# A feed-forward block's second product: its order on TensorE, the release of its weight panels, and who makes their high halves

## The chip, the cores and the metric

The kernel runs on one core of a Trainium2 chip. The metric is the device time of one execution in microseconds, lower is better. The core's engines are TensorE (PE in the profile; its weight loads are PEld), VectorE (DVE), ScalarE (ACT), GpSimd (POOL) and SyncE (SP). Each runs its own instruction stream in order; they wait for each other through semaphores.

## What is computed

One inference step of a two-layer decoder trunk in fp32, for a prompt of 1024 tokens and 8 x 4 sample tokens that share all weights. Layer 0 mixes tokens with a Conformer convolution module, layer 1 with an mLSTM. Each layer ends in a feed-forward net, which is what this change is about:

```python
for i in range(DEPTH):                     # DEPTH = 2
    mix = conv_module(x) if i % 2 == 0 else mlstm_layer(x)
    x = layer_norm(DN_ALPHA * x + mix)
    hid = square(relu(x @ ffn_w1[i]))      # 1024 -> 4096
    x = layer_norm(DN_ALPHA * x + hid @ ffn_w2[i])   # 4096 -> 1024
```

## The kernel before

**Layout.** The 1056 tokens are the columns, in three chunks of CW = 352; the features are the rows, 128 to a tile. X holds the residual stream (8 tiles of 128x1056), AH and AL its split for products.

**Split products.** An fp32 value is taken as a high half (rounded to the type fp32r) and a low half (the rest). A product of weights and data is three matmuls, high x high, high x low and low x high: lines 416 to 418 in `product`, lines 792 to 794 in `seven`. So weights need a high half WH (one copy) and a low half WL (one subtraction, RAW minus WH), and data need HH and HL (hidden units), or TH and TL (combinations of hidden units).

**Panels.** Weights come in panels of 128x1024 elements. SP loads them into RAW (two slots); the halves go to WH and WL (four slots each). Three counters order this: `w_raw` (loaded), `w_split` (low half done, PE may read; SP may load the RAW slot again), `w_free` (PE is done with a slot; raised by `free_panels`, two panels at a time, in which PE first waits for the count of finished products).

**A feed-forward net** is FB = 8 blocks of 512 hidden units: a first one (`first`), six in a hardware loop, and a last one (`last`). Every block has two phases.

- *Hidden phase.* 12 products of 24 matmuls each (4 tiles of 128 units in two pairs u, 3 chunks). For each, ACT takes relu out of PSUM to SGF (line 910), DVE squares it to HR (line 970), ACT squares it to HH (line 913), and DVE makes the low half HL = HR - HH (`low`, line 936). After chunk 1 of a tile pair, `combine` forms the sums and differences that the seven-product scheme wants (lines 944 to 949), and their high and low halves.
- *Output phase.* For groups g = 0 to 3 (256 output features each), chunks 0 and 1 together with two tile pairs form a 2x2 block product, done with seven products instead of eight: M1 to M7, 6 matmuls each (`seven`). Chunk 2 is done plainly: P0 and P1, 12 matmuls each. A block has so 4 x 66 = 264 output matmuls. The order on PE in a group is M1, M2, M5, P0, M6, M3, M7, P1, M4 (`TURN`, and the calls at the end of `ffn_pe`). M1, M6, M7 and M4 of a group go through one PSUM bank (`xbank`, two banks in turn), each on top of what is there, and after each DVE adds the bank to a tile of X (`add`, line 1003), so that the next of them waits for that add (`added`). M2 has a bank, M5 and M3 share one, P0 and P1 have one each.

**The last block** uses plain products throughout. Of it only semaphore bases move here.

**Weights of the output phase.** A group takes one RAW panel and makes two split panels of it: the panel as it came (slot 2g mod 4), and after four in-place operations on RAW (lines 675 to 681) the combined one (slot 2g+1 mod 4). POOL does this in `ffn_splits`: high half (line 671), low half (673), the four operations, high half (687), low half (689). It makes both high halves itself only for g = 0; for g = 1 to 3 ACT makes them, in `corner_highs`, after its last relu of the block (lines 697 and 700), and POOL waits for them (`a_hi`). M1(g) needs the first panel's low half, M5(g) the second's (`weights`).

**Releases.** Panels 2 and 3 of the hidden phase (slots 2, 3) are released by the `release` of P0(0), the panels of group g-1 by that of M1(g). A release sits between the first three matmuls of its product and the rest, and waits for the count `F.mm`.

**What P0(0) waits for.** `operand("plain")` waits for the last low half of chunk 2 of the hidden phase: before, `low` is called for each of the four tiles of chunk 2 by itself (128x352).

Of the kernel before, what the change touches and what calls it, by code (L numbers as in the profile page):

```python
# [7 lines left out]
ALU = mybir.AluOpType  # L8
# [29 lines left out]
FB = D_FF // 512  # L38
# [15 lines left out]
def program(nc, a, o):  # L54
    with ExitStack() as ctx:
# [315 lines left out]
        ln_c, ln_m0, ln_f0, ln_m1, ln_f1 = [Ln(n) for n in range(5)]  # L371

        FF_MM, FF_ACC = 48 * (FB - 1) + 36, 36 * (FB - 1) + 24
        FF_SQ, FF_HH, FF_HL = 20 * (FB - 1) + 12, 14 * (FB - 1) + 12, 12 * (FB - 1) + 12

        class Ff:

# [255 lines left out]
        def panel_no(l, b, k):  # L633
            return NP_F[l] + 12 * b + k

        def panel_in(l, b, k):
            return 16 * ((NR_F[l] + k) // 2 + 1 + 4 * b)

        def split_no(l, b, k):
            return NQ_F[l] + 20 * b + k  # L640
# [18 lines left out]
        def ffn_splits(pool, l, b, last=False):  # L659
            for k in range(8 if last else 4):  # L660
                split_panel(pool, panel_no(l, b, k), panel_in(l, b, k) // 16, k, split_no(l, b, k))
            for g in range(0 if last else 4):
                k, n, na, q = 4 + g, panel_no(l, b, 4 + 2 * g), NA_F[l] + 8 * b + 2 * g, split_no(l, b, 4 + 4 * g)
                raw = RAW[:, k % 2]
                a11, a12, a21, a22 = (corner(raw, j, i) for i in range(2) for j in range(2))
                if g == 0:
                    pool.wait_ge(w_raw[k % 2], panel_in(l, b, k))
                    pool.wait_ge(w_free, n - 3)
                    if not isinstance(b, int):
                        pool.sem_inc(steps_seen, 1)  # L670
                    pool.tensor_scalar(WH[:, 0], raw, 1.0, 0.0, ALU.mult, ALU.add).then_inc(a_hi, 1)
                pool.wait_ge(a_hi, na + 1)
                pool.tensor_tensor(WL[:, 2 * g % 4], raw, WH[:, 2 * g % 4].bitcast(F32), ALU.subtract).then_inc(w_split, 1)  # L673
                pool.wait_ge(w_split, n + 1)
                pool.tensor_tensor(a22, a21, a22, ALU.add).then_inc(w_hi, 1)
                pool.wait_ge(w_hi, q + 1)
                pool.tensor_tensor(a21, a11, a21, ALU.subtract).then_inc(w_hi, 1)
                pool.wait_ge(w_hi, q + 2)
                pool.tensor_tensor(a11, a22, a11, ALU.subtract).then_inc(w_hi, 1)
                pool.wait_ge(w_hi, q + 3)  # L680
                pool.tensor_tensor(a12, a12, a11, ALU.subtract).then_inc(w_hi, 1)
                pool.wait_ge(w_hi, q + 4)
                if g == 0:
                    pool.wait_ge(w_free, n - 2)
                    if not isinstance(b, int):
                        pool.sem_inc(steps_seen, 1)
                    pool.tensor_scalar(WH[:, 1], raw, 1.0, 0.0, ALU.mult, ALU.add).then_inc(a_hi, 1)
                pool.wait_ge(a_hi, na + 2)
                pool.tensor_tensor(WL[:, (2 * g + 1) % 4], raw, WH[:, (2 * g + 1) % 4].bitcast(F32), ALU.subtract).then_inc(w_split, 1)  # L689

        def corner_highs(act, l, b):

            for g in range(1, 4):
                k, n, q = 4 + g, panel_no(l, b, 4 + 2 * g), split_no(l, b, 4 + 4 * g)
                act.wait_ge(w_raw[k % 2], panel_in(l, b, k))
                act.wait_ge(w_free, n - 3)
                act.copy(WH[:, 2 * g % 4], RAW[:, k % 2]).then_inc(a_hi, 1)  # L697
                act.wait_ge(w_hi, q + 4)
                act.wait_ge(w_free, n - 2)
                act.copy(WH[:, (2 * g + 1) % 4], RAW[:, k % 2]).then_inc(a_hi, 1)  # L700

        def hidden_order(first):

# [4 lines left out]
        def hidden_bank(first, c, u, h):  # L708
            return bank_of(c, u, h) if first else 2 * c + h

        TURN = ("M1", "M2", "M5", "P0", "M6", "M3", "M7", "P1", "M4")
        YB, ZB, PB = 0, 1, (2, 3)

        def xbank(g):
            return 6 + g % 2

        def turn(g, name):

            return 9 * g + TURN.index(name)

        def ready(first, u, item):

            at_u = (0, 4)[u] if first else (0, 6)[u]
            if item == "plain":
                return (10, 12)[u] if first else (6, 12)[u]
            return at_u + ("corner", "t1", "t", "b22").index(item) + 1

        def ffn_pe(pe, l, b, first, last, before=None):

            F = ff[l]  # L730
            L = (ln_m0, ln_m1)[l]
            mm0, acc0, relu0, hl0 = F.nmm + 48 * b, F.nacc + 36 * b, F.nrelu + 12 * b, F.nhl + 12 * b
            for i, (c, u, h) in enumerate(hidden_order(first)):
                k = 2 * u + h
                if c == 0:
# [61 lines left out]
            def tile(j, c):  # L797
                return lambda k: HH[:, 2 * k + j, ch[c]], lambda k: HL[:, 2 * k + j, ch[c]]
# [15 lines left out]
            def m1(g):  # L814
                slot = weights(g, 0)
                if g == 0:
                    pe.wait_ge(F.relu, relu0 + (11 if first else 10))
                    operand("corner")
                elif g == 1:
                    pe.wait_ge(F.relu, relu0 + 12)  # L820
                added(g - 2, "M4")
                seven(xbank(g), slot, 0, 0, *tile(0, 0), True, (F.mm, mm0 + 12 + 9 * g, 2) if g else None)

            def m4(g):
                added(g, "M7")
# [2 lines left out]

            def m2(g):
                added(g - 1, "M2")  # L830
                seven(YB, 2 * g % 4, 1, 0, *tile(1, 0), True)

            def m5(g):
                slot = weights(g, 1)
# [4 lines left out]
            def plain(g, h):  # L839
                if h == 0:  # L840
                    pe.wait_ge(F.relu, relu0 + 12)
                operand("plain")
                added(g - 1, ("P0", "P1")[h])
                product(pe, PB[h], 2 * g % 4, 256, h, HH, HL, 4, ch[2], (F.mm, mm0 + 12, 2) if g + h == 0 else None).then_inc(F.mm, 1)

            def m6(g):
                operand("t")
# [11 lines left out]

            for g in range(4):  # L860
                m1(g)
                m2(g)
                m5(g)
                plain(g, 0)
                m6(g)
                m3(g)
                m7(g)
                plain(g, 1)
                m4(g)

        def raw_order(first, n):

# [14 lines left out]
        def ffn_act(act, l, b, first=False, last=False):  # L887
# [11 lines left out]
            for i, (c, u, h) in enumerate(hidden_order(first)):  # L899
# [20 lines left out]
                        ln_affine(act, L, 2, m, R_MIXG + l, R_MIXB + l)  # L920
                if first and i >= 5 and i % 2:
                    ln_prescale(act, L, i // 2 - 2) if i < 11 else None
            if not last:
                corner_highs(act, l, b)

        def ffn_dve(dve, l, b, first=False, last=False):
            F = ff[l]
            L = (ln_m0, ln_m1)[l]
            mm0, acc0, relu0 = F.nmm + 48 * b, F.nacc + 36 * b, F.nrelu + 12 * b
            sq0, hh0, hl0 = F.nsq + 20 * b, F.nhh + 14 * b, F.nhl + 12 * b  # L930

            def raw(j, c):
                return HR[:, j, ch[c]]
# [26 lines left out]
            for i, (c, u, h) in enumerate(hidden_order(first)):  # L960
                dve.wait_ge(F.relu, relu0 + i + 1)
                if last:
                    wait(dve, F.hl, hl0 + i - 1)
                    dve.tensor_tensor(SQF[:, i % 2], SGF[:, i % 2], SGF[:, i % 2], ALU.mult).then_inc(F.sq, 1)
                    dve.wait_ge(F.hh, hh0 + i + 1)
                    dve.wait_ge(F.sq, sq0 + i + 1)
                    dve.tensor_tensor(HL[:, 2 * u + h, ch[c]], SQF[:, i % 2], HH[:, 2 * u + h, ch[c]].bitcast(F32),
                                      ALU.subtract).then_inc(F.hl, 1)
                else:
                    dve.tensor_tensor(raw(2 * u + h, c), SGF[:, i % 2], SGF[:, i % 2], ALU.mult).then_inc(F.sq, 1)  # L970
                    if (c, h) == (1, 1):
                        if l and first and u == 0:
                            dve.wait_ge(d_out, 16 * (8 + HEADS))
                        combine(u, i)
                    if c == 2:
                        dve.wait_ge(F.sq, sq0 + raw_order(first, i) + 1)
                        dve.wait_ge(F.hh, hh0 + squared(first, i))
                        low(HL[:, 2 * u + h, ch[2]], HR[:, 2 * u + h, ch[2]], HH[:, 2 * u + h, ch[2]])
                if first and i == 1:
                    ln_inverse(dve, L, 2)  # L980
                    ln_scale(dve, L, X, 2)
                if first and i == 3:
                    for m in range(2):
                        ln_low(dve, L, X, 2, m)
# [19 lines left out]

            for g in range(4):
                add(g, "M1", 0, 0, xbank(g))
                add(g, "M2", 0, 0, YB, "M1")
                add(g, "M5", 1, 1, ZB)
                add(g, "P0", 0, 2, PB[0])
                add(g, "M6", 0, 1, xbank(g))  # L1010
                add(g, "M3", 0, 1, ZB, "M6")
                add(g, "M7", 1, 1, xbank(g), "M5")
                add(g, "P1", 1, 2, PB[1])
                add(g, "M4", 1, 0, xbank(g))

        def mdec(ap, w):
            return ap.rearrange("p (b w) -> p b w", w=w)
# [1969 lines left out]
```

## Time and profile before

| | |
|---|---|
| median of 3 runs | 3138.85 us (3138.0 to 3143.83) |
| the profiled execution: its own time | 3138.85 us |
| the profiled execution: span of its instructions | 3137.1 us |
| TensorE busy | 3012.0 us, 96% |
| VectorE / ScalarE / GpSimd busy | 1704.2 / 904.6 / 1100.3 us |
| mean granted TensorE clock | 0.989 of full speed |

The time of an execution is what the runs are compared by. The span reaches from the first to the last instruction of the profiled execution, and all moments below are microseconds from its start. Matmuls are pipelined, each recorded at about twice the step between two of them; so stalls are read from the starts of neighbouring matmuls.

### The profile page before, as it was taken

What the parts mean: (1) busy time and instruction counts of PE and PEld (TensorE: products, weight loads), DVE (VectorE), ACT (ScalarE), POOL (GpSimd) and SP (SyncE); (2) the same over time, 40 slices, a digit from 0 to 9 for tenths busy, and PEclk for the clock granted to TensorE, in tenths of its full rate; (3) what the DMA queues carried; (4) which work ended last, traced back from release to release, by engine and by line L of the source; (5) the groups of instructions that cost most, each with busy time, mean ns of one, the idle gap of its engine ahead of it and who ended that gap; (6) DMA issues with size and microseconds to landing.
All of it is one profiled execution on the core that took longest, in us unless ns stands there. A gap on an engine that the chain in (4) does not pass through costs nothing.

```text
span 3137.1 us, 51072 instructions
## 1 busy us (share of the span) xinstructions
PE 3012.0 (96%) x19688; PEld 2792.9 (89%) x19688; DVE 1704.2 (54%) x2598; ACT 904.6 (29%) x1587; POOL 1100.3 (35%) x775
## 2 busy tenths in 40 slices
PE   7998899999999999999989999999999999999997
PEld 7885789999999988999967878777998999999996
DVE  4877456444444454444358687878227444444445
ACT  4000543222222224111144444534106122222213
POOL 3232126545556432333201110112323655655540
PEclk9999999999999999999999999999999999999998
DMA  7555211111111113333255564747311111111111
GB/s 219 146 137 140 88 41 45 44 41 47 47 53 47 54 47 123 112 107 111 89 189 202 200 238 177 258 160 270 109 42 34 55 48 53 47 40 40 47 54 56
DMA packets 277973, 317.96 MB, mean 101 GB/s; under 512 B 25877, under 2 KB 217621, under 8 KB 276610
## 3 DMA queue, kind: packets, MB, share of 16 engines
q1 hardware_dynamic: 257577, 250.01, 25.8%
q10 hardware_dynamic: 12960, 40.04, 3.3%
q0 software_dynamic: 7296, 25.96, 2.4%
q8 instruction: 98, 1.61, 0.2%
q14 instruction: 42, 0.34, 0.0%
HBM read 224.63 MB, written 92.19 MB: 101 GB/s over the span
## 4 chain that ended last, share of the span: by engine, by line
PE 41%; PEld 20%; DVE 12%; issue 11%; POOL 7%; ACT 6%; DMA 1%; SPq 0%; POOLq 0%; PEldq 0%; another core or an unknown queue 0%; DVEq 0%; ACTq 0%
PE ps L416 10%; PE ps L417 9%; PE ps L418 9%; PEld ps L418 5%; PEld ps L416 4%; PEld ps L417 4%; PEld ps L794 2%; PEld ps L792 2%; PEld ps L793 2%; POOL WL L689 2%; POOL WL L673 2%; PE ps L2327 2%; PE ps L1379 2%; PE ps L1422 1%; ACT X L499 1%
## 5 line engine op out<-in xcount | busy, mean ns | idle before, releaser
L416 PE MATMUL ps<-AH,WH 128*128 128x352 f32 x3072 | 1000.2, 326 | 7.3 <-ACT SO L1100 4.1
L418 PE MATMUL ps<-AH,WL 128*128 128x352 f32 x3072 | 986.5, 321 | 0.0
L417 PE MATMUL ps<-AL,WH 128*128 128x352 f32 x3072 | 986.4, 321 | 0.0
L416 PEld LDWEIGHTS ps<-AH,WH 128*128 128x128 f32 x3072 | 577.5, 188 | 32.8 <-issue 22.6
L417 PEld LDWEIGHTS ps<-AL,WH 128*128 128x128 f32 x3072 | 578.7, 188 | 1.1 <-issue 0.2
L418 PEld LDWEIGHTS ps<-AH,WL 128*128 128x128 f32 x3072 | 577.8, 188 | 0.0
L401 POOL TENSOR_SCALAR WH<-RAW 128x1024 fp32r<-128x1024 f32 x144 | 171.9, 1194 | 836.0 <-PEq L423 636.2
L1003 DVE TENSOR_TENSOR X<-X,ps 128x352 f32<-128x352 f32 x504 | 262.6, 521 | 317.8 <-PE ps L794 163.6
L403 POOL TENSOR_TENSOR WL<-RAW,WH 128x1024 fp32r<-128x1024 f32 x144 | 377.4, 2621 | 12.0
L970 DVE TENSOR_TENSOR HR<-SGF 128x352 f32<-128x352 f32 x168 | 109.8, 658 | 290.6 <-ACT SGF L910 288.9
L910 ACT ACTIVATE SGF<-ps 128x352 f32<-128x352 f32 x192 | 88.4, 462 | 614.7 <-PE ps L418 608.9
L416 PE MATMUL ps<-HH,WH 128*128 128x352 f32 x640 | 211.1, 330 | 3.6 <-DVE HL L936 3.6
L673 POOL TENSOR_TENSOR WL<-RAW,WH 128x1024 fp32r<-128x1024 f32 x56 | 136.4, 2435 | 201.3 <-ACT WH L697 200.0
L418 PE MATMUL ps<-HH,WL 128*128 128x352 f32 x640 | 206.5, 323 | 0.0
L417 PE MATMUL ps<-HL,WH 128*128 128x352 f32 x640 | 206.3, 322 | 0.0
L2750 DVE SCALAR_TENSOR_TENSOR CB<-U,PR,CB 128x32 f32<-128x32 f32 (+3 forms) x180 | 157.3, 933 | 0.7
L792 PE MATMUL ps<-HH,WH 128*128 128x352 f32 x448 | 145.9, 326 | 10.4 <-POOL WL L689 5.7
L689 POOL TENSOR_TENSOR WL<-RAW,WH 128x1024 fp32r<-128x1024 f32 x56 | 136.2, 2433 | 53.0 <-ACT WH L700 51.8
L793 PE MATMUL ps<-HL,WH 128*128 128x352 f32 x448 | 144.3, 322 | 0.0
L794 PE MATMUL ps<-HH,WL 128*128 128x352 f32 x448 | 144.3, 322 | 0.0
L1422 PE MATMUL ps<-QT,XCH 128*128 128x256 f32 (+1 forms) x640 | 137.0, 359 | 0.0
L416 PEld LDWEIGHTS ps<-HH,WH 128*128 128x128 f32 x640 | 121.2, 189 | 9.5 <-issue 8.7
(349 smaller groups left out, 5231.3 us busy)
## 6 DMA issues: line engine op xcount, KB each, us to landing
RAW<-in_ffn_w SPq DMA_DIRECT2D x128, 512.0 KB, 3.6
CT<-in_state_mlstm_C SPq DMA_DIRECT2D x32, 1024.0 KB, 5.4
out_C_s<-CT SPq DMA_DIRECT2D x32, 1024.0 KB, 5.7
RAW<-in_ml_w_in SPq DMA_DIRECT2D x32, 512.0 KB, 3.9
RAW<-in_conv_w_pw SPq DMA_DIRECT2D x24, 512.0 KB, 8.2
STK<-u_scratch SPq DMA_DIRECT2D x64, 184.0 KB, 3.8
xc_scratch<-XC ACTq DMA_DIRECT2D x16, 528.0 KB, 2.7
so_scratch<-SO ACTq DMA_DIRECT2D x16, 528.0 KB, 3.7
```

What stands on the lines that cost most here:

```text
L401: pool.tensor_scalar(WH[:, k % 4], RAW[:, k % 2], 1.0, 0.0, ALU.mult, ALU.add).then_inc(w_hi, 1)
L403: pool.tensor_tensor(WL[:, k % 4], RAW[:, k % 2], WH[:, k % 4].bitcast(F32), ALU.subtract).then_inc(w_split, 1)
L416: pe.matmul(ps[:, bank, 0:CW], wh[:, k, cols], hi[:, k, cs], start=(k == 0), stop=False)
L417: pe.matmul(ps[:, bank, 0:CW], wh[:, k, cols], lo[:, k, cs], start=False, stop=False)
L418: mm = pe.matmul(ps[:, bank, 0:CW], wl[:, k, cols], hi[:, k, cs], start=False, stop=(k == nk - 1))
L673: pool.tensor_tensor(WL[:, 2 * g % 4], raw, WH[:, 2 * g % 4].bitcast(F32), ALU.subtract).then_inc(w_split, 1)
L689: pool.tensor_tensor(WL[:, (2 * g + 1) % 4], raw, WH[:, (2 * g + 1) % 4].bitcast(F32), ALU.subtract).then_inc(w_split, 1)
L792: pe.matmul(ps[:, bank, 0:CW], wh, hi(k), start=(start and k == 0), stop=False, skip_group_check=True)
L793: pe.matmul(ps[:, bank, 0:CW], wh, lo(k), start=False, stop=False, skip_group_check=True)
L794: mm = pe.matmul(ps[:, bank, 0:CW], wl, hi(k), start=False, stop=(k == 1), skip_group_check=True)
L1003: dve.tensor_tensor(x, x, ps[:, bank, 0:CW], ALU.add).then_inc(F.acc, 1)
L1422: mm = pe.matmul(ps[:, 3 + q % 2, o_:256], xch(h)[:, dt, i * P:(i + 1) * P], QT[:, dt, tc * 256 + o_:tc * 256 + 256], start=(dt == 0), sto ...
```

## The change

On PE, M4 of a group moves from the end of its own group to a place behind M1 of the next one; M4 of group 3 closes the block. P1 and M7 change places. The releases move: that of hidden panels 2 and 3 from P0(0) to M1(0), and that of group g-1's panels from M1(g) to M2(g), there waiting for M4(g-1). On DVE the adds follow the new order, and the two low halves of chunk 2 of a tile pair become one instruction of 128x704, after the second square. POOL makes all high halves of the output phase's panels; `corner_highs` is gone from ACT. The rest is counting: `turn`, `ready`, and 10 low halves per block in place of 12.

```diff
-        FF_SQ, FF_HH, FF_HL = 20 * (FB - 1) + 12, 14 * (FB - 1) + 12, 12 * (FB - 1) + 12
+        FF_SQ, FF_HH, FF_HL = 20 * (FB - 1) + 12, 14 * (FB - 1) + 12, 10 * (FB - 1) + 12
...
@@ ffn_splits (POOL)
-                if g == 0:
-                    pool.wait_ge(w_raw[k % 2], panel_in(l, b, k))
-                    pool.wait_ge(w_free, n - 3)
-                    if not isinstance(b, int):
-                        pool.sem_inc(steps_seen, 1)
-                    pool.tensor_scalar(WH[:, 0], raw, 1.0, 0.0, ALU.mult, ALU.add).then_inc(a_hi, 1)
+                pool.wait_ge(w_raw[k % 2], panel_in(l, b, k))
+                pool.wait_ge(w_free, n - 3)
+                if not isinstance(b, int):
+                    pool.sem_inc(steps_seen, 1)
+                pool.tensor_scalar(WH[:, 2 * g % 4], raw, 1.0, 0.0, ALU.mult, ALU.add).then_inc(a_hi, 1)
...
-                if g == 0:
-                    pool.wait_ge(w_free, n - 2)
-                    if not isinstance(b, int):
-                        pool.sem_inc(steps_seen, 1)
-                    pool.tensor_scalar(WH[:, 1], raw, 1.0, 0.0, ALU.mult, ALU.add).then_inc(a_hi, 1)
+                pool.wait_ge(w_free, n - 2)
+                if not isinstance(b, int):
+                    pool.sem_inc(steps_seen, 1)
+                pool.tensor_scalar(WH[:, (2 * g + 1) % 4], raw, 1.0, 0.0, ALU.mult, ALU.add).then_inc(a_hi, 1)
...
-        def corner_highs(act, l, b):
-
-            for g in range(1, 4):
-                k, n, q = 4 + g, panel_no(l, b, 4 + 2 * g), split_no(l, b, 4 + 4 * g)
-                act.wait_ge(w_raw[k % 2], panel_in(l, b, k))
-                act.wait_ge(w_free, n - 3)
-                act.copy(WH[:, 2 * g % 4], RAW[:, k % 2]).then_inc(a_hi, 1)
-                act.wait_ge(w_hi, q + 4)
-                act.wait_ge(w_free, n - 2)
-                act.copy(WH[:, (2 * g + 1) % 4], RAW[:, k % 2]).then_inc(a_hi, 1)
...
-        TURN = ("M1", "M2", "M5", "P0", "M6", "M3", "M7", "P1", "M4")
+        TURN = ("M1", "M4", "M2", "M5", "P0", "M6", "M3", "P1", "M7")
...
         def turn(g, name):
-            return 9 * g + TURN.index(name)
+            if name == "M4":
+                g += 1
+            if g == 4:
+                return 35
+            i = TURN.index(name)
+            return 9 * g - 1 + i if g else i - (i > 0)
 
         def ready(first, u, item):
-            at_u = (0, 4)[u] if first else (0, 6)[u]
+            at_u = (0, 4)[u] if first else (0, 5)[u]
             if item == "plain":
-                return (10, 12)[u] if first else (6, 12)[u]
+                return (9, 10)[u] if first else (5, 10)[u]
...
@@ ffn_pe
-                seven(xbank(g), slot, 0, 0, *tile(0, 0), True, (F.mm, mm0 + 12 + 9 * g, 2) if g else None)
+                seven(xbank(g), slot, 0, 0, *tile(0, 0), True, (F.mm, mm0 + 12, 2) if g == 0 else None)
...
-                seven(YB, 2 * g % 4, 1, 0, *tile(1, 0), True)
+                seven(YB, 2 * g % 4, 1, 0, *tile(1, 0), True, (F.mm, mm0 + 12 + turn(g - 1, "M4") + 1, 2) if g else None)
...
-                product(pe, PB[h], 2 * g % 4, 256, h, HH, HL, 4, ch[2], (F.mm, mm0 + 12, 2) if g + h == 0 else None).then_inc(F.mm, 1)
+                product(pe, PB[h], 2 * g % 4, 256, h, HH, HL, 4, ch[2]).then_inc(F.mm, 1)
...
             for g in range(4):
                 m1(g)
+                if g:
+                    m4(g - 1)
                 m2(g)
                 m5(g)
                 plain(g, 0)
                 m6(g)
                 m3(g)
+                plain(g, 1)
                 m7(g)
-                plain(g, 1)
-                m4(g)
+            m4(3)
...
@@ ffn_act
-            if not last:
-                corner_highs(act, l, b)
...
@@ ffn_dve
-                    if c == 2:
+                    if (c, h) == (2, 1):
+                        both = slice(2 * u, 2 * u + 2)
                         dve.wait_ge(F.sq, sq0 + raw_order(first, i) + 1)
                         dve.wait_ge(F.hh, hh0 + squared(first, i))
-                        low(HL[:, 2 * u + h, ch[2]], HR[:, 2 * u + h, ch[2]], HH[:, 2 * u + h, ch[2]])
+                        low(HL[:, both, ch[2]], HR[:, both, ch[2]], HH[:, both, ch[2]])
...
             for g in range(4):
                 add(g, "M1", 0, 0, xbank(g))
+                if g:
+                    add(g - 1, "M4", 1, 0, xbank(g - 1))
                 add(g, "M2", 0, 0, YB, "M1")
                 add(g, "M5", 1, 1, ZB)
                 add(g, "P0", 0, 2, PB[0])
                 add(g, "M6", 0, 1, xbank(g))
                 add(g, "M3", 0, 1, ZB, "M6")
+                add(g, "P1", 1, 2, PB[1])
                 add(g, "M7", 1, 1, xbank(g), "M5")
-                add(g, "P1", 1, 2, PB[1])
-                add(g, "M4", 1, 0, xbank(g))
+            add(3, "M4", 1, 0, xbank(3))
```

## Rows read from the trace of the kernel before

**Rows 1.** The page, its head: span and busy time of TensorE

```profile
span 3137.1 us, 51072 instructions
...
PE 3012.0 (96%) x19688; PEld 2792.9 (89%) x19688; DVE 1704.2 (54%) x2598; ACT 904.6 (29%) x1587; POOL 1100.3 (35%) x775
```

**Rows 2.** Windows, one loop block of the first net: busy us (instructions) of each engine

```profile
853.28:941.74 88.46, 88.11 (x554) 87.83 (x554) 40.26 (x68) 19.80 (x32) 47.54 (x34) 1.00 0.16 47
```

**Rows 3.** List of PE's waits from 500 to 1072 us: total, times, longest

```profile
PE ps L792 <- POOL WL L689: 2.1, 6, 0.3
```

**Rows 4.** Timeline of PE around M5(1): start and duration in us, line, tiles

```profile
865.53 0.32 PE L794 MATMUL ps<-HH,WL 128*128 128x352 f32 x1
...
866.46 0.32 PE L793 MATMUL ps<-HL,WH 128*128 128x352 f32 x1
```

**Rows 5.** Timeline of POOL, group 0 in mid-phase of the same block

```profile
830.84 1.06 POOL L671 TENSOR_SCALAR WH<-RAW 128x1024 fp32r<-128x1024 f32 x1 [15.69 <-PEq L423]
831.98 2.54 POOL L673 TENSOR_TENSOR WL<-RAW,WH 128x1024 fp32r<-128x1024 f32 x1
...
839.52 2.55 POOL L689 TENSOR_TENSOR WL<-RAW,WH 128x1024 fp32r<-128x1024 f32 x1
```

**Rows 6.** Timeline of ACT and of DVE at the same place

```profile
830.74 0.47 ACT L910 ACTIVATE SGF<-ps 128x352 f32<-128x352 f32 x1 [2.49 <-PE ps L418]
...
831.24 1.03 DVE L970 TENSOR_TENSOR HR<-SGF 128x352 f32<-128x352 f32 x1 [0.85 <-ACT SGF L910]
832.39 2.52 DVE L936 TENSOR_TENSOR HL<-HR,HH 128x352 fp32r<-128x352 f32 x1
```

**Rows 7.** Timelines of PE, ACT, DVE and POOL from the hidden phase's end on

```profile
853.12 0.32 PE L418 MATMUL ps<-AH,WL 128*128 128x352 f32 x1
...
856.13 0.32 PE L416 MATMUL ps<-HH,WH 128*128 128x352 f32 x1
...
853.63 0.47 ACT L910 ACTIVATE SGF<-ps 128x352 f32<-128x352 f32 x1 [2.49 <-PE ps L418]
...
854.77 0.53 DVE L936 TENSOR_TENSOR HL<-HR,HH 128x352 fp32r<-128x352 f32 x1
...
863.67 2.40 POOL L689 TENSOR_TENSOR WL<-RAW,WH 128x1024 fp32r<-128x1024 f32 x1 [1.23 <-ACT WH L700]
866.03 2.39 POOL L673 TENSOR_TENSOR WL<-RAW,WH 128x1024 fp32r<-128x1024 f32 x1
...
872.92 2.39 POOL L689 TENSOR_TENSOR WL<-RAW,WH 128x1024 fp32r<-128x1024 f32 x1 [1.23 <-ACT WH L700]
```

**Rows 8.** Timelines of PE and DVE, last matmul of M7(0) and its add

```profile
860.76 0.32 PE L794 MATMUL ps<-TH,WL 128*128 128x352 f32 x1
...
861.20 0.52 DVE L1003 TENSOR_TENSOR X<-X,ps 128x352 f32<-128x352 f32 x1 [0.43 <-PE ps L794]
```

**Rows 9.** The line of the adds (L1003): shortest, median and longest ns, first and last

```profile
L1003 DVE TENSOR_TENSOR X<-X,ps x504: 512/522/524, 501.1 to 3001.5; 128x352 f32<-128x352 f32 x168
```

**Rows 10.** Timelines of POOL and DVE in the first block of the first net

```profile
486.82 2.56 POOL L673 TENSOR_TENSOR WL<-RAW,WH 128x1024 fp32r<-128x1024 f32 x1
...
495.76 2.52 POOL L689 TENSOR_TENSOR WL<-RAW,WH 128x1024 fp32r<-128x1024 f32 x1
...
487.14 2.98 DVE L936 TENSOR_TENSOR HL<-HR,HH 128x704 fp32r<-128x704 f32 x1
...
500.69 0.52 DVE L936 TENSOR_TENSOR HL<-HR,HH 128x352 fp32r<-128x352 f32 x1
```

**Rows 11.** List of PE's waits from 490 to 506 us, in the first block

```profile
PE ps L792 <- issue: 2.3, 1, 2.3
PE ps L416 <- DVE HL L936: 1.8, 1, 1.8
```

**Rows 12.** Windows in the first block; granted clock behind the five engines

```profile
490.00:497.00 7.00, 4.65 (x30) 4.40 (x29) 6.97 (x7) 5.75 (x8) 6.59 (x6) 1.00 0.01 2
501.00:505.00 4.00, 3.64 (x14) 3.67 (x15) 1.62 (x5) 1.04 (x1) 2.36 (x1) 0.57 0.03 9
```

More of the change, by code:

```diff
@@ L731, in ffn_pe @@
             L = (ln_m0, ln_m1)[l]
-            mm0, acc0, relu0, hl0 = F.nmm + 48 * b, F.nacc + 36 * b, F.nrelu + 12 * b, F.nhl + 12 * b
+            mm0, acc0, relu0, hl0 = F.nmm + 48 * b, F.nacc + 36 * b, F.nrelu + 12 * b, F.nhl + 10 * b
             for i, (c, u, h) in enumerate(hidden_order(first)):
@@ L929, in ffn_dve @@
             mm0, acc0, relu0 = F.nmm + 48 * b, F.nacc + 36 * b, F.nrelu + 12 * b
-            sq0, hh0, hl0 = F.nsq + 20 * b, F.nhh + 14 * b, F.nhl + 12 * b
+            sq0, hh0, hl0 = F.nsq + 20 * b, F.nhh + 14 * b, F.nhl + 10 * b
             def raw(j, c):
```

## Prediction

> **What bounds the kernel now.** I read the page first: TensorE (PE) is busy for 96% of the span at almost full clock [rows 1]. The two feed-forward nets hold most of it. Each has eight blocks: a first one, six in a loop, a last one that the edit leaves alone. I then took one loop block as a window, from the first matmul of its output phase to the same matmul a block later: 88.46 us, of which PE is busy 88.11, while VectorE (DVE) has 40, ScalarE (ACT) 20 and GpSimd (POOL) 48 [rows 2]. A loop block has 288 hidden and 264 output matmuls. The list of PE's waits over the first net shows one kind of wait in the loop: six times, once per block, L792 waits for POOL's L689 [rows 3]. In the timeline this is M5 of group 1: its second matmul starts 0.93 us after the last of M2, where two steps would do [rows 4]. With one step at (88.46 - 0.61)/552 = 0.159 us the stall is 0.93 - 0.32 = 0.61 us. That is all a loop block has to give: 12 x 0.61 = 7.3 us, 0.23% of the whole. So the question is less what the edit saves than whether its new orders make PE wait somewhere.
>
> I place every event of the block by matmuls from 853.28, where the output phase starts: old order M1 at 0, M2 6, M5 12, P0 18, M6 30, M3 36, M7 42, P1 48, M4 60.
>
> **A. Earlier release, and the high halves on POOL.** Panels 2 and 3 are now released inside M1(0), not inside P0(0), and POOL itself makes the high half of group 1. Before, ACT made it, POOL's low half of group 1 came late, and L689 of that group ended at 863.67 + 2.40 = 866.07 [rows 7], just too late for M5(1). When will POOL start now? The same construct stands in the middle of the hidden phase: a release after the first three matmuls of a product. There ACT's relu starts at 830.74 and POOL's copy at 830.84 [rows 5, 6]. The last relu of the block starts at 853.63 [rows 7], so POOL's copy starts at 853.73. A whole group on POOL is 839.52 + 2.55 - 830.84 = 11.23 us with DVE in its way [rows 5]. Undisturbed, from L673 of group 2 to the end of its L689 it is 872.92 + 2.39 - 866.03 = 9.28, ACT's copy in the middle included [rows 7]; with POOL's own first copy, 1.06 and a gap of 0.08 [rows 5], 10.4. Group 1 ends at about 864.9, M5(1) will not wait: -0.61 us.
>
> But this start puts POOL on top of DVE's last work of the hidden phase, and the trace shows what comes of it. At 831.24 DVE's square takes 1.03 us; it ends 0.37 us after POOL's copy (830.84 + 1.06). DVE's low half starts at 832.39, POOL's L673 is running since 831.98, and the DVE instruction takes 2.52 us instead of 0.52: it ends 0.39 us after POOL [rows 5, 6, 10]. So a DVE instruction that meets a running POOL one is held to its end. The adds out of PSUM are not: 504 of them lie between 512 and 524 ns, under all that POOL does [rows 9]. Shifted by 853.63 - 830.74 = 22.89 us, POOL's L673 of group 1 runs until 834.52 + 22.89 = 857.41.
>
> **B. One low half in the place of two.** The last low half now covers both columns, 128x704. Such a one, held by POOL, ended 0.74 us after it (487.14 + 2.98 against 486.82 + 2.56) [rows 10]. In the new order it is ready at about 855.3, after the held square, and POOL got there first at 854.87. It ends at 857.41 + 0.74 = 858.15; before, it ran at 854.77 for 0.5 us [rows 7]. P0(0) waits for it, and everything of PE is queued behind P0(0). After a wait PE resumes so that its second matmul comes 0.39 us after the release (866.46 against 866.07 [rows 4, 7]), as if the first came at 0.23. So P0(0) starts in effect at 858.38 instead of 856.13 [rows 7]: +2.25 us. DVE's adds of M1, M2 and M5 are queued behind the low half and finish by 859.8, before M6 (860.3) and M3 (861.3) need them. The other merged one, in mid-phase, delays nothing PE waits for: its operands are needed twenty us later.
>
> The Trainium skill, page "SBUF — State Buffer", section "Who interferes with whom", says that a DVE tensor_tensor with both inputs in SBUF and a GpSimd instruction that reads SBUF exclude each other, and that the later one is fully blocked until the first is done. Fully blocked, L673 would take 2.40 + 0.29 at 831.98, where the row has 2.54; by the page the low half, and the sum's twelve terms, would come 0.15 us later, 1.8 us in all. I go by the row.
>
> **C. M4 behind the next group's M1.** M4(g) waits for DVE's add of M7(g), since they share a bank. Before, P1 (12 matmuls) lay between. Its add starts 0.44 us after its last matmul does, 861.20 against 860.76 [rows 8]. Then 0.52 us for the add [rows 9] and 0.23 to resume: 1.19 us. For groups 0 to 2 the six matmuls of M1(g+1) cover 7 x 0.159 = 1.12, which leaves 0.07 each, bounds 0 and 0.1: +0.2 us a block. For group 3 nothing lies between M7 and M4: 1.19 - 0.16 = +1.03 us a block, at its end, with the next hidden phase queued behind.
>
> **D. Can POOL keep up?** Groups 2 and 3 start at the release in M2(g), after M4(g-1). POOL then starts some 0.6 us after the last matmul waited for does (by A: 853.73 against 853.12, the last hidden one [rows 7]). Group 2: M4(0) is at 66 to 71, so with A and B at 866.9; POOL from 867.5 to 877.9; M5(2), at 144, is due at 878.6 less the 0.23. Group 3: POOL from 878.1 to 888.5, M5(3), at 210, due at 889.2 less 0.23. It fits, with 0.4 us to spare: +0. The cover is that thin because a group is 66 x 0.159 = 10.5 us of PE and 10.4 of POOL. The next block's panels 0 and 1 follow until about 896, the load of panel 1 (queued on SP behind the last split) included, and are needed at 898.8 and 902.6. The copies taken off ACT are worth nothing: ACT is 20 us of 88 busy.
>
> **E. First blocks.** Here DVE is held already while POOL works on group 0, and only the last low half at 500.69 lets P0(0) go [rows 10]. With the early release POOL doesn't stop at 495.76 + 2.52 = 498.28, but goes on. Then, by the same 0.38 and 0.74: merged low half until 499.0, POOL's copy until 499.9, square i=10 until 500.3, POOL's L673 until 502.55, square i=11 until 502.9, one more RAW instruction until 503.5, low half until 504.25. Against 501.21: +3.0 us, and C's 1.23: +4.2 us for each of two. No stall of M5(1) was there to save.
>
> **Sum.** Loop block: -0.61 + 2.25 + 0.2 + 1.03 = +2.87, times 12 = +34.4. First blocks 2 x 4.2 = +8.5. Together +43 us. The profiled execution took 3138.85 us, 1.75 more than its span, and is itself the median shown: 3138.85 + 43 = 3182.
>
> **Rivals.**
> 1. *POOL misses the low half.* If the release came half a us later, DVE's low half would get in between POOL's copy and L673, and end by 855.6 or so; P0(0) is then not late. Left are -0.61 + 1.23 for twelve and 1.23 for two: +10 us, 3149; with the first blocks' 3.0 still there, 3155. For it: the decision hangs on 0.4 us. Against: the mid-phase construct is the same to the instruction, and repeats in all twelve blocks. 12%.
> 2. *The clock falls.* The first block has PE waits of 2.3 and 1.8 us within 9 us [rows 11]. In the 4 us around the end of the last one the granted clock was 0.57, the lower level (1.2 GHz) for most of it, and PE ran 14 matmuls where (4.00 - 0.36)/0.159 = 23 fit: 9 x 0.159 = 1.4 us lost. In the 7 us that hold the wait of 2.3 us it stayed at 1.00, 2.4 GHz [rows 12]. If the new 2.25 us brought it down each time: 12 x 1.4 = +17, 3199. Against: that one wait of the same length did not. 6%.
> 3. *POOL becomes the bound.* If a group takes the 11.2 us of the contended case instead of 10.4, M5(2) is 0.35 us late and M5(3) another 0.7: 14 x 1.05 = +15, 3197. Against: in the output phase DVE mostly reads PSUM. 6%.
> 4. *Faster.* The place is M5(1), the price -0.61 x 12 = -7.3: 3131.5. It decides only if the new waits of B and C together cost under 0.1 us a block, that is, if DVE's last low half were not held and M7's add were hidden. C's end of block has nothing to hide it. 4%.
>
> **The numbers.** My forecast is 3182, chance 72%, its own range 3172 to 3190 (C's inner term 0 to 0.3 a block, B's stall by 0.4 either way, the clock in the first blocks up to 1.4 each beyond today's). Cases 2 and 3 reach to 3199, so 3168 to 3200 holds 0.72 + 0.12, less a little for what I size wrongly. Case 1 stays outside. About 0.2% (6.3 us) is what a measurement of this kernel can tell from no change. Faster by more: 3%, the larger part of case 4. Within: 4%, its rest and the low end of case 1. Slower: 93%.
>
> **What would show it.** M5(1) without a wait; POOL's first copy of group 1 about 0.1 us after the last relu's start; DVE's last 128x704 low half at nearly 3 us; L416 on HH waiting some 2 us for L936, once in each of 14 blocks; M4(3) waiting 0.8 us or so for an add, at each block's end. A loop block of about 91.3 us. Wrong if DVE's last low half stays under 1.2 us, if the clock dips in loop blocks, or if PE waits for L689 in groups 2 or 3.

## Result and the profile after

The changed kernel takes 3190.2 us, median of 4 runs (3188.5 to 3195.2), against 3139.5 for the kernel before: ratio 1.0162, 95% interval 1.0144 to 1.0179. It is 51 us slower; 43 were forecast.

The head of the page: the same number of matmuls, a span 54.1 us longer in the two profiled executions [rows 1].

```profile
span 3191.2 us, 50998 instructions
...
PE 3032.7 (95%) x19688; PEld 2805.5 (88%) x19688; DVE 1736.7 (54%) x2570; ACT 817.0 (26%) x1503; POOL 1205.5 (38%) x859
```

PE's waits in the six loop blocks of the first net (what waits, for whom: us in total, times, longest). The wait for POOL in M5(1) is gone [rows 3]. Two others have come, each once per block.

```profile
PE ps L416 <- DVE HL L928: 11.4, 6, 1.9
PE ps L784 <- DVE X L996: 4.2, 6, 0.7
```

The first of them is P0(0), which waits for DVE's low half. These are the timelines of ACT, DVE, POOL and PE around the end of a hidden phase (start, duration, line, tiles, idle before):

```profile
593.67 0.47 ACT L904 ACTIVATE SGF<-ps 128x352 f32<-128x352 f32 x1 [2.49 <-PE ps L418]
...
594.17 1.03 DVE L962 TENSOR_TENSOR HR<-SGF 128x352 f32<-128x352 f32 x1 [1.50 <-ACT SGF L904]
595.33 2.86 DVE L928 TENSOR_TENSOR HL<-HR,HH 128x704 fp32r<-128x704 f32 x1
...
593.77 1.07 POOL L670 TENSOR_SCALAR WH<-RAW 128x1024 fp32r<-128x1024 f32 x1 [11.30 <-PEq L423]
...
594.92 2.51 POOL L672 TENSOR_TENSOR WL<-RAW,WH 128x1024 fp32r<-128x1024 f32 x1
...
596.02 0.32 PE L786 MATMUL ps<-HH,WL 128*128 128x352 f32 x1
598.24 0.43 PE L416 MATMUL ps<-HH,WH 128*128 128x352 f32 x1 [1.90 <-DVE HL L928]
598.50 0.32 PE L417 MATMUL ps<-HL,WH 128*128 128x352 f32 x1
```

POOL's copy starts 0.10 us after the last relu. DVE's square ends 0.36 us after that copy, its low half at 598.19, 0.76 after POOL's subtraction (597.43). PE's second matmul comes 2.48 us after the last of M5 where two steps make 0.32: P0(0) waits 2.16 us.

The second is M4(3). Timelines of PE and DVE at the block's end:

```profile
636.65 0.32 PE L786 MATMUL ps<-TH,WL 128*128 128x352 f32 x1
637.68 0.43 PE L784 MATMUL ps<-TH,WH 128*128 128x352 f32 x1 [0.70 <-DVE X L996]
637.94 0.33 PE L785 MATMUL ps<-TL,WH 128*128 128x352 f32 x1
...
637.10 0.52 DVE L996 TENSOR_TENSOR X<-X,ps 128x352 f32<-128x352 f32 x1 [0.52 <-PE ps L786]
```

The add of M7 starts 0.45 us after M7's last matmul; the wait costs 1.29 - 0.32 = 0.97 us.

Windows from one output phase to the next (length, then busy us of PE, PEld, DVE, ACT, POOL, then granted clock), and a short one behind a P0(0):

```profile
593.35:684.55 91.20, 88.60 (x553) 87.92 (x553) 42.82 (x66) 13.52 (x26) 54.99 (x40) 1.00 0.16 46
684.55:777.40 92.85, 90.25 (x555) 89.58 (x554) 42.80 (x66) 13.51 (x26) 54.94 (x40) 0.98 0.15 45
```

```profile
690.00:693.50 3.50, 3.50 (x14) 3.50 (x13) 1.24 (x3) 0.00 (x0) 2.99 (x5) 0.53 0.00 0
```

So loop blocks come in two lengths. Five of the twelve take about 91.2 us instead of 88.46 [rows 2]. Seven take about 92.8: in them the granted clock falls to its lower level (1.2 GHz) for ten or eleven matmuls after P0(0)'s wait, 14 matmuls in 3.5 us where 22 would run.

In the first block of the first net P0(0) waits 4.8 us where it waited 1.8 [rows 11]; the list for it:

```profile
PE ps L416 <- DVE HL L928: 4.8, 1, 4.8
PE ps L784 <- issue: 2.4, 1, 2.4
PE ps L784 <- POOL WL L687: 0.8, 1, 0.8
```

**The account of the 54.1 us of span**, block by block, from hidden phase to hidden phase: twelve loop blocks at +2.79, 33.5; the fallen clock in seven of them, 10.8; first blocks 88.15 - 84.32 = 3.8 and 89.04 - 84.40 = 4.6; outside the fourteen blocks 1.4.

### The profile page after: what moved, and what is told of

The parts are those of the page before. It is cut to its first block, busy times and chain, and to the rows that moved or that the text cites. A ratio compares the mean times of both kernels' runs of the same rounds, so it can differ in the third digit from the quotient of the medians.

```text
span 3191.2 us, 50998 instructions
## 1 busy us (share of the span) xinstructions
PE 3032.7 (95%) x19688; PEld 2805.5 (88%) x19688; DVE 1736.7 (54%) x2570; ACT 817.0 (26%) x1503; POOL 1205.5 (38%) x859
## 4 chain that ended last, share of the span: by engine, by line
PE 74%; DVE 13%; ACT 7%; issue 4%; DMA 1%; SPq 0%; POOL 0%; DVEq 0%; ACTq 0%; another core or an unknown queue 0%; POOLq 0%
PE ps L416 17%; PE ps L417 17%; PE ps L418 17%; PE ps L784 4%; PE ps L785 4%; PE ps L786 4%; DVE HL L928 2%; PE ps L2322 2%; PE ps L1374 1%; PE ps L1417 1%; ACT X L499 1%; DVE CB L2745 1%; DVE CT L1811 1%; DVE HR L962 1%; PE ps L1383 1%
## 5 line engine op out<-in xcount | busy, mean ns | idle before, releaser
L401 POOL TENSOR_SCALAR WH<-RAW 128x1024 fp32r<-128x1024 f32 x144 | 172.8, 1200 | 833.9 <-PEq L423 631.2
L403 POOL TENSOR_TENSOR WL<-RAW,WH 128x1024 fp32r<-128x1024 f32 x144 | 377.3, 2620 | 12.0
L962 DVE TENSOR_TENSOR HR<-SGF 128x352 f32<-128x352 f32 x168 | 125.6, 754 | 295.7 <-ACT SGF L904 295.5
L670 POOL TENSOR_SCALAR WH<-RAW 128x1024 fp32r<-128x1024 f32 x56 | 60.3, 1078 | 443.4 <-PEq L423 443.2
L672 POOL TENSOR_TENSOR WL<-RAW,WH 128x1024 fp32r<-128x1024 f32 x56 | 138.4, 2471 | 4.7
L928 DVE TENSOR_TENSOR HL<-HR,HH 128x704 fp32r<-128x704 f32 (+1 forms) x112 | 136.0, 1235 | 6.3
```

What stands on the lines that cost most here:

```text
L401: pool.tensor_scalar(WH[:, k % 4], RAW[:, k % 2], 1.0, 0.0, ALU.mult, ALU.add).then_inc(w_hi, 1)
L403: pool.tensor_tensor(WL[:, k % 4], RAW[:, k % 2], WH[:, k % 4].bitcast(F32), ALU.subtract).then_inc(w_split, 1)
L928: dve.tensor_tensor(lo, both, hi.bitcast(F32), ALU.subtract).then_inc(F.hl, 1)
```

## Experiments

Nine kernels. Medians stand beside the kernel before on the same chip; "block" is a loop block, from hidden phase to hidden phase.

### The changed kernel with single parts undone

**e1: the release of panels 2 and 3 back in P0(0).**

```diff
-                seven(xbank(g), slot, 0, 0, *tile(0, 0), True, (F.mm, mm0 + 12, 2) if g == 0 else None)
+                seven(xbank(g), slot, 0, 0, *tile(0, 0), True)
...
-                product(pe, PB[h], 2 * g % 4, 256, h, HH, HL, 4, ch[2]).then_inc(F.mm, 1)
+                product(pe, PB[h], 2 * g % 4, 256, h, HH, HL, 4, ch[2], (F.mm, mm0 + 12, 2) if g + h == 0 else None).then_inc(F.mm, 1)
```

> The changed kernel, with the release of hidden panels 2 and 3 back in P0(0); all else as changed. Theory (POOL's early instructions hold DVE's last low half): that low half takes about 0.9 us, P0(0) doesn't wait, and the clock doesn't fall in loop blocks. POOL's group 1 starts 2 us later, so M5(1) waits 0.6 us again; M4(3) still waits 1.0. Loop block 89.4 to 89.5 us, whole about 3153. Rival (the wait comes from the merged low half or from the order of M4): P0(0) still waits about 2 us, whole 3180 or more.

Measured: 3160.5 us against 3140.5, ratio 1.0063 (1.0046 to 1.0080). Block 90.23 on average, clock never down. PE's waits over five and a half blocks:

```profile
PE ps L784 <- POOL WL L687: 5.3, 6, 0.9
PE ps L784 <- DVE X L996: 3.5, 5, 0.7
```

P0(0)'s wait is gone, so the order of M4 and the merging alone do not cause it. The timelines of DVE and POOL show why: POOL begins only when the low half is done, and that takes 0.89 us.

```profile
680.23 0.89 DVE L928 TENSOR_TENSOR HL<-HR,HH 128x704 fp32r<-128x704 f32 x1
...
681.52 1.06 POOL L670 TENSOR_SCALAR WH<-RAW 128x1024 fp32r<-128x1024 f32 x1 [13.65 <-PEq L423]
```

My size was off: M5(1) waits 1.1 to 1.2 us, not 0.6. The release stands behind P0(0)'s wait for the low half, and POOL starts 0.40 us after that low half's end.

**e2: the early release stays, ACT makes the high halves of groups 1 to 3.** ACT gets one more wait, so that its count cannot run ahead of POOL's.

```diff
+        def corner_highs(act, l, b):
...
                 act.wait_ge(w_free, n - 3)
+                act.wait_ge(w_split, n)
                 act.copy(WH[:, 2 * g % 4], RAW[:, k % 2]).then_inc(a_hi, 1)
```

> The changed kernel with the early release kept, but ACT making the high halves of groups 1 to 3 again (with one more wait, for the low half before it). Theory: ACT copies only after its own last square, some 1.9 us after POOL would have started, so POOL's first instruction of group 1 meets no DVE work that it can hold. P0(0) doesn't wait, M5(1) doesn't either (its low half is ready at about 865.1 on the old scale, needed at 865.5). Loop block 88.8 to 88.9 us, whole about 3146. Rival (the early release itself delays P0(0), by PE's own wait or otherwise): P0(0) still late by 2 us, whole 3180 or more.

Measured: 3149.8 us against 3140.5, ratio 1.0032 (1.0020 to 1.0045), block 88.98. Timelines of ACT, DVE and POOL at the end of a hidden phase:

```profile
678.10 0.50 ACT L921 ACTIVATE HH<-SGF 128x352 fp32r<-128x352 f32 x1
678.50 1.03 ACT L698 CAST WH<-RAW 128x1024 fp32r<-128x1024 f32 x1
...
678.75 0.89 DVE L944 TENSOR_TENSOR HL<-HR,HH 128x704 fp32r<-128x704 f32 x1
...
679.61 2.41 POOL L673 TENSOR_TENSOR WL<-RAW,WH 128x1024 fp32r<-128x1024 f32 x1 [13.22 <-ACT WH L698]
```

ACT's copy starts 0.90 us after the last relu (at 677.60; POOL's started 0.10 us after it) and runs over DVE's low half, which still takes 0.89 us, and neither P0(0) nor M5(1) waits in a loop block. So it is neither the early release nor the copy as such, but that POOL runs then: here POOL starts at 679.61, when the low half is done.

**e3: M7 ahead of P1 in group 3.**

```diff
-                plain(g, 1)
-                m7(g)
-            m4(3)
+                if g < 3:
+                    plain(g, 1)
+                    m7(g)
+            m7(3)
+            plain(3, 1)
+            m4(3)
```

DVE's adds and `turn` follow.

> The changed kernel, but in group 3 M7 comes before P1 again, so that 12 matmuls lie between M7 and M4 at the block's end. Theory: the 0.97 us wait at the block's end goes, nothing else: loop block 90.3 us where the clock stays up, whole 14 x 0.97 = 14 us under the changed kernel, about 3176, with the clock still falling in about half of the loop blocks. Rival (the clock falls because of both waits together): the falls go too, whole about 3165.

Measured: 3182.5 us, ratio 1.0131 (1.0114 to 1.0148). Blocks with the clock up take 90.2 us, 1.0 less than the changed kernel's, and PE's list for the loop of the first net has lost the second entry:

```profile
PE ps L416 <- DVE HL L933: 11.3, 6, 1.9
```

The whole fell by less than the 14 us, since in this profile the clock fell in ten of twelve blocks instead of seven. The rival falls: the clock falls without the wait at the block's end too.

**e4: the two low halves of chunk 2 made one by one.**

```diff
-                    if (c, h) == (2, 1):
-                        both = slice(2 * u, 2 * u + 2)
+                    if c == 2:
...
-                        low(HL[:, both, ch[2]], HR[:, both, ch[2]], HH[:, both, ch[2]])
+                        low(HL[:, 2 * u + h, ch[2]], HR[:, 2 * u + h, ch[2]], HH[:, 2 * u + h, ch[2]])
```

> The changed kernel with the two low halves of chunk 2 made one by one again (128x352 each). Theory: the last one is still held by POOL's subtraction, ends 0.39 instead of 0.74 us after it, P0(0) waits about 1.8 us: 0.35 us a block, whole about 5 us under the changed kernel, 3185. Rival (merging them is what made P0(0) late): P0(0) doesn't wait, whole 3150.

Measured: 3179.6 us, ratio 1.0122 (1.0105 to 1.0138). PE's waits in the first net's loop, and a window over it (the granted clock stands behind the five engines):

```profile
PE ps L416 <- DVE HL L928: 9.8, 6, 1.6
PE ps L784 <- DVE X L995: 4.1, 6, 0.7
```

```profile
550.87:1095.70 544.83, 530.88 (x3314) 526.99 (x3314) 262.47 (x412) 81.06 (x156) 325.09 (x240) 1.00 0.16 46
```

P0(0) still waits, 1.87 us by PE's starts, 0.29 less: the merging is not the cause, but it adds to it. The unexpected part is the clock. With a wait of 1.6 instead of 1.9 us in the list it fell in none of the twelve blocks, which all take 90.80: against 91.25 that is 0.29 us at P0(0) and 0.16 of shorter steps between PE's matmuls further on, whose cause is open. Twelve times 0.45 us and 10.8 of clock less, 2.2 and 1.2 more in the first blocks make 12.8 us; the two spans lie 11.2 apart, the medians 10.6 (3190.2 and 3179.6, on chips on which the kernel before takes 3139.5 and 3140.5).

### The kernel before with single parts of the change

**e5: only the early release.** M1(0) takes the release from P0(0), as in the change; ACT keeps the copies, with the wait of e2.

```diff
-                seven(xbank(g), slot, 0, 0, *tile(0, 0), True, (F.mm, mm0 + 12 + 9 * g, 2) if g else None)
+                seven(xbank(g), slot, 0, 0, *tile(0, 0), True, (F.mm, mm0 + 12 + 9 * g, 2))
```

> The kernel before with one part of the change: hidden panels 2 and 3 released in M1(0). ACT still makes the high halves (with one more wait, for the low half before it), order of products and low halves as before. Theory: ACT's copy comes after its last square, holds nobody, and M5(1)'s wait of 0.61 us goes: loop block 87.9 us, whole 12 x 0.6 = 7 us under the kernel before, about 3133 (ratio 0.998). Rival (the early release costs P0(0) something by itself, or the gain is given back in the first blocks): 3140 or more.

Measured: 3133.4 us against 3139.6, ratio 0.9981 (0.9972 to 0.9990). All twelve blocks take 87.85 and PE waits nowhere in the loop. But the first blocks took 86.7 and 88.1 us in the profiled execution. Timelines of POOL, DVE and PE there:

```profile
502.41 2.34 POOL L673 TENSOR_TENSOR WL<-RAW,WH 128x1024 fp32r<-128x1024 f32 x1 [1.24 <-ACT WH L698]
...
502.46 2.67 DVE L971 TENSOR_TENSOR HR<-SGF 128x352 f32<-128x352 f32 x1
505.16 0.93 DVE L937 TENSOR_TENSOR HL<-HR,HH 128x352 fp32r<-128x352 f32 x1
...
506.23 0.63 PE L416 MATMUL ps<-HH,WH 128*128 128x352 f32 x1 [3.76 <-DVE HL L937]
```

The first block's hidden phase ends with DVE behind; even ACT's copy then comes early enough for POOL's subtraction to meet DVE's last square. This execution, 3138.4 us, gave nearly all of the gain back that way. The median of eleven gave back little; that the meeting varies from run to run is the likely reason, but only one execution was profiled.

**e6: early release and POOL's copies.**

> The kernel before with the early release and POOL making all high halves; order of products and the two separate low halves as before. Theory: P0(0) waits 1.9 us as in the run with two low halves, M5(1) doesn't wait, no wait at the block's end, clock stays up: loop block 89.7 to 89.8 us, first blocks 5 us longer each, whole about 3166. Rival (the new order of M4 has a part in P0(0)'s wait): loop block under 89 us, whole under 3155.

Measured: 3164.4 us against 3139.6, ratio 1.0073 (1.0057 to 1.0088); block 89.77, clock up in all twelve loop blocks. PE's waits in the first net's loop:

```profile
PE ps L416 <- DVE HL L921: 9.7, 6, 1.6
```

This pair of edits brings e4's wait in P0(0), 1.87 us, without anything of the new order.

**e7: only POOL's copies.**

> The kernel before with POOL making all high halves, release in P0(0) and everything else as before. Theory: POOL starts behind DVE's last low half and holds nobody; its group 1 is ready later than with ACT's copies, and M5(1) waits 1.1 to 1.2 us instead of 0.61: loop block 89.0, whole about 6 us over the kernel before, 3147. Rival (POOL, at 10.6 us a group to PE's 10.5, becomes the bound and M5(2) and M5(3) wait too): loop block 90 or more, 3158 or more.

Measured: 3146.2 us, ratio 1.0018 (1.0009 to 1.0028); block 88.92. M5(1) waits 0.92 us by PE's starts, 0.3 more than before and less than I forecast; the other 0.15 us of the block are slightly longer steps between PE's matmuls further on. P0(0) doesn't wait, and POOL keeps up in groups 2 and 3 to within some hundredths of a us.

### What can be kept

**e8: the changed kernel with ACT's copies (e2) and e3's last group.**

> The changed kernel with both costs taken out: ACT makes the high halves of groups 1 to 3, and in group 3 M7 comes before P1. What stays of the change is the early release, M4 behind the next M1, and the merged low halves. Theory: loop block 89.0 - 0.97 = 88.0 us, under the 88.46 of the kernel before, whole 3135 to 3137. Rival (the moved M4 has costs inside the block that the other waits hid): 3142 or more.

Measured: 3136.6 us against 3139.6, ratio 0.9988 (0.9979 to 0.9997). Block 88.00: M4 behind the next M1 and the merged low halves, which remain, cost 0.15 us more than e5's order. They gave nothing.

**e9: the early release in the loop blocks alone.** ACT has e2's wait here too.

```diff
-                seven(xbank(g), slot, 0, 0, *tile(0, 0), True, (F.mm, mm0 + 12 + 9 * g, 2) if g else None)
+                seven(xbank(g), slot, 0, 0, *tile(0, 0), True, (F.mm, mm0 + 12 + 9 * g, 2) if g or not first else None)
...
-                (F.mm, mm0 + 12, 2) if g + h == 0 else None).then_inc(F.mm, 1)
+                (F.mm, mm0 + 12, 2) if first and g + h == 0 else None).then_inc(F.mm, 1)
```

> The kernel before with the early release in the six loop blocks of each net alone; the first blocks release in P0(0) as before. ACT makes the high halves. Theory: loop blocks 87.85 us as in the run with the early release everywhere, first blocks 84.3 to 84.4 us as in the kernel before (not 86.7 and 88.1, which came from POOL's L673 of group 1 meeting DVE's last work there). Whole 12 x 0.61 = 7.3 us under the kernel before, about 3132 (ratio 0.9977). Rival (first blocks vary for another reason): first blocks over 86 us in this profile too.

Measured: 3132.7 us against 3141.2, ratio 0.9975 (0.9964 to 0.9985), the lowest ratio here, though its interval overlaps that of e5. First blocks 84.27 and 84.36, as before. A window over the loop of the first net: PE is busy for all of it.

```profile
540.03:1067.10 527.07, 527.07 (x3314) 527.07 (x3313) 248.01 (x412) 118.13 (x192) 285.46 (x204) 1.00 0.16 48
```

## Why the prediction came out as it did

Direction, places and most sizes were right; one step of the sum failed, the clock. With it the median, 3190.2, came out at the upper end of the forecast's own range of 3172 to 3190.

- **A, M5(1).** Forecast -0.61 us. Right: no wait there; e5 and e9 show it alone, 87.85 against 88.46.
- **A and B, DVE held by POOL.** Forecast: copy 0.10 us after the relu, low half 0.74 us behind POOL's subtraction, P0(0) +2.25. Measured 0.10, 0.76 and 2.16. The cause is shown from both sides: e1 and e2 take POOL's early start away in two ways and the wait goes; e6 brings it into the kernel before, where e5 and e7, with one of its two edits each, have none. The Trainium skill's rule of the forecast, page "SBUF — State Buffer", section "Who interferes with whom", holds in kind: whichever comes second waits. In size the row decides again: POOL's subtraction, issued 0.28 us before DVE's square ended, took 2.51 us and not 2.40 + 0.28 = 2.68.
- **C, the block's end.** Forecast +1.03, measured 0.97; e3 removes it alone. For groups 0 to 2 I put 0.07 each; PE's starts show some 0.02 each. That is not all: -0.61, 2.16, 0.97 and three times 0.02 make 2.58 of the block's 2.79. The other 0.2 us are steps of 0.164 to 0.167 us instead of 0.159 between some thirty matmuls behind an M4. e8, which keeps the order, has them in part of its blocks (0.15 us a block in all over e5), e5 has none; their cause is open.
- **D.** POOL keeps up, as forecast. The group takes 10.6 us rather than 10.4, since a gap of 0.27 us lies before its second copy; the spare time covered that.
- **E, first blocks.** Forecast 4.2 each, 8.5 for both; measured 3.8 and 4.6. In the first net P0(0) came 3.0 us later, as forecast, and M4(3) waited 0.9. In the second some 1.3 of the 4.6 us are ten more matmuls at the lower clock behind P0(0)'s wait. That the sum agrees is luck in part.
- **The clock: the failed step.** The sum had nothing for it in loop blocks; rival 2 was given 6%, with the argument that one wait of 2.3 us in the first block had left the clock up [rows 11, 12]. One instance was too little. The clock fell in seven of twelve blocks of the profiled execution, 10.8 us, about the whole difference between the 43 us forecast and the 54 between the two spans. The rival overstated it in turn, by having it fall every time. The Trainium skill, page "TensorE: Matmul & The Clock Gate", section "HAM oscillation — how this bites in real kernels", describes a matmul kernel whose clock goes down again at each of its waits for a DMA, some 3 to 5 us long. The traces here show the same with P0(0)'s wait of 1.9 us, though not each time (17 of 24 loop blocks in the changed kernel and e3), and not with one of 1.6 us (none of 24 in e4 and e6).

Left open: why the clock falls in some blocks and not in others of the same kernel, since their timelines are alike up to the fall; what lengthens PE's steps by 0.005 to 0.008 us in part of the blocks; and what makes up the 1.4 us outside the blocks, which is no more than runs of one kernel differ by.

## What to carry to other kernels

Before work is released earlier, or moved from ScalarE to GpSimd, look at what VectorE is doing at the new moment: with both operands in SBUF it is held to the end of GpSimd's instruction, here 2.4 us for a subtraction of 128x1024, and the critical wait may hang on it. A saved wait of 0.6 us was real and could be had alone; together with an edit that costs 0.5 us a block by itself it turned into a loss of 1.3 us a block. When an accumulation is moved next to the one whose result it must wait for, look at the last trip of the loop too, where the covering work is missing.

## What the hardware showed unexpectedly

In the profiled executions of the changed kernel and e3, a single idle time of PE early in the output phase, 1.9 us long, was enough to bring the granted clock from 2.4 to 1.2 GHz for ten or eleven matmuls, 1.6 us lost, in 17 of 24 loop blocks; in e4 and e6 1.6 us of idling was not, in 24 of 24. Between the changed kernel and e4 three tenths of a microsecond on the wait so cost more through the clock than by themselves: 10.8 us against 12 x 0.29 = 3.5.
